# The first unit of a fused attention and recurrence block taken tile by tile, with the halo's x and recurrence behind it

## What was changed

The first unit's slots are reordered: for each of its own four tiles gate, v, k, q; then k and v of the halo. Its loads: four weights and x tiles 4, 5, 6 are asked for at the start; tile 7 behind the rotary multiply of k's tile 4, tile 3 behind that of k's tile 5, and tiles 0, 1, 2 at slots 20, 24, 28, without a wait for an earlier tile. The first table and the first v bias go to the head of SyncE's list, and each later one of the first three tables waits for one tile earlier. v of the first group waits for its own x tile alone. The halo's recurrence starts at 30.2 slots instead of 18.2, at a pitch of 1/32 of the rest.

```diff
@@ unit_slots
     out = []
+    if u == 0:
+        for j in range(4):
+            out += [("s", 0, 36, 4 + j, 0, 512), ("v", 0, 24, 1 + 4 * j, 4), ("k", 0, 12, 4 + j, 0, 512), ("q", 0, 0, 4 + j, 0, 512)]
+        return out + [("k", 0, 12, 3, 384, 128), ("v", 0, 24, 0, 1)]
     for j in range(4):
@@ schedule
-    first, pitch = 18.2, (at - 16.0) / 32
+    first, pitch = 30.2, (at - 28.0) / 32
@@ sp_program
-                    if p < NTB:
-                        sp.wait_ge(d_x[4 + p], 16)
+                    if 0 < p < NTB:
+                        sp.wait_ge(d_x[3 + p], 16)
...
                         if u:
                             sp.wait_ge(s_vk, VS[u - 1])
-                        sp.dma_start(out=vb, in_=vb_d[u]).then_inc(d_vb, 16)
-
+                            sp.dma_start(out=vb, in_=vb_d[u]).then_inc(d_vb, 16)
+
+            sp.dma_start(out=vb, in_=vb_d[0]).then_inc(d_vb, 16)
             pieces(0, 2)
@@ pe_program
+                        elif d == 1:
+                            wait_x(2048 + 128 * (tile - 1), 2048 + 128 * tile)
                         else:
                             wait_x(2048, 4096)
@@ pool_program
             load(0)
             load_x(4)
-            load(1)
-            load(2)
+            for i in range(1, 4):
+                load(i)
             load_x(5)
+            load_x(6)
...
-            nextl = 3
-
-            xnext = [6, 7, 3, 2, 1, 0]
-            xprev = {6: 4, 7: 5, 3: 6, 2: 7, 1: 3, 0: 2}
+            nextl = 4
+
+            xafter = {("k", 0, 4): 7, ("k", 0, 5): 3}
+            xslot = {20: 0, 24: 1, 28: 2}
...
-                if xnext and kind in "kqv":
-                    pool.wait_ge(d_x[xprev[xnext[0]]], 16)
-                    load_x(xnext.pop(0))
+                if n in xslot:
+                    load_x(xslot[n])
...
                     rope += 1
+                    if (kind, e[1], e[3]) in xafter:
+                        load_x(xafter[kind, e[1], e[3]])
```

## What the kernel has to compute

```python
proj = x @ w_in[l] + b_in[l]          # x: (4, 4096, 1024)
q, k, v, g_attn, u_lru, g_lru, gate_logits = jnp.split(proj, SPLIT_POINTS, axis=-1)
q = rope(...); k = rope(...)
for g, (window, dilation) in enumerate(((128, 1), (512, 4), (2048, 16))):
    o_g, lse_g = dilated_band_attention(q[:, :, g], k[:, :, g], v[:, :, g], window, dilation)
attn = (softmax of the lse over the groups, weighted sum of o_g) * jax.nn.silu(g_attn)
y_a = attn @ w_attn_proj[l]
u = causal_depthwise_conv(u_lru, conv_w[l], conv_b[l])
h = rg_lru(u, ...)                     # a linear recurrence over the positions
y_b = (h * jax.nn.silu(g_lru)) @ w_lru_proj[l]
merged = sigmoid(gA) * y_a + sigmoid(gB) * y_b
x = layer_norm(DEEPNORM_ALPHA * x + merged @ w_out[l] + b_out[l], ...)
```

## The kernel as it stood

| | |
|---|---|
| time, median of 3 runs | 1222.1 us (1218.88 to 1224.59) |
| profiled execution | 1221.19 us |
| its span, slowest of 8 cores | 1219.6 us (1211.2 to 1219.6) |
| TensorE busy | 1082.5 us (89%) |
| VectorE busy | 834.1 us (68%) |
| ScalarE busy | 571.8 us (47%) |
| GpSimd busy | 401.9 us (33%) |
| DMA moved | 135.08 MB |

### One profiled run, no edit

One profiled execution on the slowest core, in us unless ns is written; L12 is line 12 of the kernel. 1 busy time (PEld: TensorE's weight loads), 2 busy tenths in 40 slices (PEclk: granted clock), 3 DMA queues, 4 the chain that ended last, 5 costly groups with the idle time before them and its releaser, 6 DMA issues.

```text
span 1219.6 us, 24936 instructions; the slowest of 8 cores (1211.2 to 1219.6 us)
## 1 busy us (share of the span) xinstructions
PE 1082.5 (89%) x7712; PEld 554.0 (45%) x7712; DVE 834.1 (68%) x1118; ACT 571.8 (47%) x764; POOL 401.9 (33%) x513
## 2 busy tenths in 40 slices
PE   3669999997999889989899988678999999999992
PEld 1345565545474535464545553223444443444441
DVE  0245585697684695954876946877677677789678
ACT  2116555664735555626465544466555344452110
POOL 2233321222412133313132324585454443421201
PEclk9779999998999989989999998799999999999997
DMA  9994453432533234423344331999776565666623
GB/s 151 198 170 116 99 141 74 85 85 65 152 84 96 63 96 110 123 59 99 72 105 115 110 49 31 174 185 147 111 103 96 84 134 112 115 129 144 143 82 121
DMA packets 79567, 135.08 MB, mean 111 GB/s; under 512 B 10192, under 2 KB 41040, under 8 KB 79440
## 3 DMA queue, kind: packets, MB, share of 16 engines
q0 software_dynamic: 42448, 62.75, 34.4%
q1 hardware_dynamic: 36992, 70.74, 18.5%
HBM read 172.46 MB, written 8.39 MB: 148 GB/s over the span
## 4 chain that ended last, share of the span: by engine, by line
PE 64%; DVE 13%; issue 9%; DMA 8%; ACT 2%; POOL 2%; DVEq 1%; SPq 1%; POOLq 0%; ACTq 0%
PE pA L524 12%; PE pSS L524 8%; PE pT L524 6%; PE pB L524 5%; DMA s_XT<-xT 5%; PE pY L691 4%; PE pA L632 4%; PE pB L700 3%; PE pSS L557 3%; DVE s_arena L897 2%; DMA s_wbf<-s_arena 2%; PE pT L632 2%; DVE s_arena L867 2%; PE pX L681 2%; PE pA L666 2%
## 5 line engine op out<-in xcount | busy, mean ns | idle before, releaser
L1173 POOL TENSOR_TENSOR s_arena<-s_arena 128x512 f32<-128x512 bf16 (+1 forms) x120 | 158.3, 1320 | 375.7 <-ACT s_arena L764 218.7
L524 PE MATMUL pA<-s_XT,s_wbf 128*128 128x512 bf16 (+1 forms) x1000 | 240.3, 387 | 26.4 <-DMA s_XT<-xT 16.9
L1107 POOL DMA_DIRECT2D s_wbf<-win x176 | 96.3, 549 | 242.2 <-PE pA L524 91.5
L867 DVE TENSOR_TENSOR s_arena<-s_wbf,s_arena 128x512 f32<-128x512 bf16 (+1 forms) x120 | 93.4, 779 | 108.6 <-DMA s_wbf<-s_arena 105.6
L524 PEld LDWEIGHTS pA<-s_XT,s_wbf 128*128 128x128 bf16 x1000 | 96.1, 100 | 151.4 <-issue 51.2
L738 ACT ACTIVATE s_arena<-pSS 128x1024 bf16<-128x1024 f32 x96 | 98.3, 1024 | 82.1 <-PE pSS L570 81.6
L524 PE MATMUL pT<-s_XT,s_wbf 128*128 128x512 bf16 (+1 forms) x480 | 118.7, 392 | 12.2 <-DMA s_XT<-xT 5.7
L880 DVE TENSOR_TENSOR s_arena<-s_arena 128x512 bf16<-128x512 f32 (+1 forms) x120 | 108.1, 901 | 21.3 <-DVE s_arena L867 18.4
L524 PE MATMUL pSS<-s_XT,s_wbf 128*128 128x512 bf16 x512 | 120.1, 380 | 0.0
L524 PE MATMUL pB<-s_XT,s_wbf 128*128 128x512 bf16 x376 | 94.8, 397 | 9.1 <-DMA s_XT<-xT 3.9
L1144 POOL TENSOR_SCALAR s_arena<-s_CB,s_cst 128x128 bf16<-128x128 bf16 x128 | 92.1, 733 | 31.3 <-PE pB L666 18.3
(11 more groups left out here) (156 smaller groups left out, 1808.9 us busy)
## 6 DMA issues: line engine op xcount, KB each, us to landing
s_wbf<-win POOLq DMA_DIRECT2D x176, 256.0 KB, 4.9
s_arena<-tab SPq DMA_DIRECT2D x68, 512.0 KB, 4.2
s_wbf<-s_arena SPq DMA_DIRECT2D x232, 64.0 KB, 2.2
s_XT<-xT POOLq DMA_DIRECT2D x8, 1024.0 KB, 16.4
s_arena<-xres SPq DMA_DIRECT2D x16, 512.0 KB, 3.6
y<-s_arena SPq DMA_DIRECT2D x16, 512.0 KB, 2.8
s_arena<-bd POOLq DMA_DIRECT2D x40, 64.0 KB, 5.0
s_XT<-wlp POOLq DMA_DIRECT2D x8, 256.0 KB, 7.7
```

What stands on the lines that cost most here:

```text
L524: ins = pe.matmul(dst, lhsT=w[:, 128 * kc:128 * kc + 128], rhs=mov(kc), start=(kc == 0), stop=(kc == 7))
L867: dve.tensor_tensor(out=t2[:, 0:cols], in0=ks[i % NKS][:, 0:cols], in1=TB[p % NTB][:, 512 + c0:512 + c0 + cols], op=ALU.mult).then_inc(s_t ...
L1107: pool.dma_start(out=wbf[b], in_=win_d[key[0]]).then_inc(d_w[b], 16)
L1173: pool.tensor_tensor(out=t1[rope % NT1][:, 0:cols], in0=kn[rope % NKN][:, 0:cols], in1=TB[p % NTB][:, c0:c0 + cols], op=ALU.mult).then_inc ...
```

## On the chip

Run time went down by 1.5%.

The changed kernel takes 1204.65 us (1203.35 to 1205.72, 4 runs) against 1222.01 us (1218.88 to 1224.59, 4 runs) before: a ratio of 0.9852, with a 95% interval of 0.9822 to 0.9882, so 17.4 us faster. The spans of the eight cores went from 1211.2 to 1219.6 us down to 1193.5 to 1204.1 us; their mean from 1216.7 to 1197.9 us.

A forecast was written before the change was run, and what follows sets the result against it. TensorE was taken to bound the kernel where the change acts, from 80 to 230 us, and to be kept waiting by DMA up to 80.6 us. 1222 - 15 + 5 = 1212 us, range 1203 to 1222 us.

The forecast's parts named there:

- the three terms of the sum: Whole kernel: 15 us won by TensorE's earlier start, 4 us back in the second unit, 1 us back from 230 us on.
- the start: Second unit's beginning: TensorE starts for good at about 66 us instead of 80.6, so 15 us won.
- the price of the swaps beside x: Second unit: tiles 0 to 2 land beside its swaps, with two swap buffers and no halo recurrence filling gaps; 4 us back.
- the denser recurrence: From 230 us on: the halo's recurrence lies closer where VectorE already works 43.2 of 50 us; 1 us more.
- DMA holds TensorE up to 80.6 us: First 80 us: TensorE busy 39.7 us, otherwise waiting for x, then 15.34 us for a weight queued behind unneeded x tiles.
- the strongest way to the other side: Second unit runs at its swaps' pace, recurrence lengthens VectorE-bound stretches; all 15 us and more lost, 1230 us; slower: 0.11.
- Tile by tile: First unit: TensorE gets four slots per arriving x tile; the unit ends near 58 us, its last rotary near 63.

## Afterwards

### Why the prediction was right, and where its sum went wrong

The main cause is the one forecast: the halo's x tiles 0, 1 and 2, 3 MB that the first unit doesn't need, no longer land in front of the second unit's weights. With everything else of the change kept and only those three tiles asked for early again, the kernel took 1219.63 and 1220.89 us instead of 1204.65, and TensorE stood 24.6 us for a single weight that took 29.68 us to land. The forecast was 1212 us, 1203 to 1222; it came out 1204.65, near the lower end: of the three terms of the sum the start was 2.4 us too small, the price of the swaps beside x came to about 0.5 us instead of 4, and the denser recurrence gave time instead of taking 1 us.

- **DMA holds TensorE up to 80.6 us, by x tiles that the first unit doesn't need.** Right. Not said was that two waits end there almost together: on the slowest core the weight landed last, on cores 2, 3 and 4 the eviction of v by VectorE (L958) came last, which works in order behind rotaries that wait for their swaps. With the tiles moved, the wait for that eviction is all but gone, with the new slot order and with the old one (0.2 us on one core). Two readings were slightly off and moved nothing: the two 21 us pieces of the chain are the landings of tiles 5 and 7, not of 4, 5 and 6, and from 14.4 to 47.0 us a tile landed every 10.9 us, not 10.5.
- **TensorE starts for good at 66 instead of 80.6 us: 15 us won.** The time was good (65.1 to 71.2 us over the cores, mean 67.5), the difference was not. At 80.6 us the kernel before begins the second unit's first slot; at 67.5 us the changed one begins its second slot, with a slot and a scores step already done. At the same mark, the first projection behind that slot and those scores, the cores went from 84.9 to 67.5 us on average: 17.4 us. This term was 2.4 us too small.
- **What the 17.4 us are made of** was not in the forecast, which speaks of waits. Up to that mark the same 256 matmuls kept TensorE busy 44.6 us before and 36.5 us in the changed kernel, and it stood idle 40.3 and 31.0 us (means of the eight cores, with a mean granted clock of 0.82 and 0.94). So 9.3 us are shorter waits and 8.1 us are matmuls that ran faster. Eight matmuls of 512 columns took 3.57 us behind the wait that ends at 80.59 us, at a granted clock of 0.50 (the lower level, 1.2 GHz), and 1.89 us later, at 1.00 (2.4 GHz). The slowest cores, before and changed, up to the mark (TensorE's busy time is the second number behind the stretch, the granted clock the third from the end):

```profile
0.00:85.48 85.48, 44.61 (x256) 24.40 (x256) 20.80 (x37) 14.70 (x22) 24.09 (x33) 0.83 1.07 177
```

```profile
0.00:69.72 69.72, 37.49 (x256) 20.58 (x257) 20.79 (x34) 15.73 (x23) 21.60 (x29) 0.91 0.95 166
```

- **Tiles 0 to 2 land during the second unit, beside its swaps: 4 us back.** Too large by most of its size. The swaps did slow down, as forecast (5 us or more): from a median of 2.1 us (before, 85 to 125 us) to 5.4 us (changed, 70 to 110 us). But TensorE hardly waited for swaps there: in the 145 us behind the mark it stood idle 0.7 us before and 1.2 us in the changed kernel, on the mean core. The issues of the two kernels in these stretches, before first, and the changed kernel's busy time:

```profile
s_wbf<-s_arena SPq DMA_DIRECT2D x18, 64.0 KB, 2.1
```

```profile
s_XT<-xT POOLq DMA_DIRECT2D x3, 1024.0 KB, 12.9
...
s_wbf<-s_arena SPq DMA_DIRECT2D x16, 64.0 KB, 5.4
```

```profile
70.00:130.00 60.00, 59.70 (x524) 30.91 (x523) 28.64 (x41) 29.48 (x41) 23.33 (x21) 0.97 0.82 179
```

  59.70 of 60 us busy with a DMA share of 0.82: the slots and the scores of the second unit cover a swap of 5 us. That also disposes of the strongest way to the other side, a second unit at the pace of its swaps.
- **The denser recurrence costs 1 us more from 230 us on.** Wrong in sign, as far as it can be told. From the mark to the last reciprocal, which closes attention, the cores took 698.0 us before and 695.0 us in the changed kernel. With the recurrence moved alone it was 693.9 us, with the three tiles put in front again 693.7 and with the old slot order put back 694.0; with the early recurrence and the new slot order it was 696.3 us. TensorE's idle time in the first 645 us of that stretch says the same: 35.8 and 35.1 us in the two kernels with the early recurrence, 32.7 to 33.5 us in the four with the late one. So the late recurrence gave this stretch 2 to 4 us and took none. A part of that is made up for by a later mark: where the tiles stay in front, the last reciprocal comes only 1 to 2 us earlier with the late recurrence (781.0 against 782.9 us, 781.1 against 782.3). The time of the kernel with the recurrence alone rests on one execution, 1219.8 us against 1222.21 to 1224.68 us: the gain in the whole time is likely, not shown.
- **The rest of the balance.** From the last reciprocal to the end the mean core took 433.8 us before and 435.4 us after, 1.6 us given back, for a reason that was not traced. So 17.4 at the start, 3.0 won in attention, 1.6 lost behind it: 18.8 us on the mean core, 17.4 us in the time of the slowest.
- **Tile by tile.** The forecast named the slot order as part of how the early end of the first unit comes about. It isn't needed: with the old order put back the kernel took 1203.25 us (1202.41 to 1205.56), and the new order alone on the kernel before took 1221.94 us against 1222.21 to 1224.68 (ratio 0.9983, 0.9952 to 1.0015). That GpSimd stands still for no tile is not enough by itself either, since it stood still for none in the kernel that had the three tiles in front again. Whether it is needed besides stays open: no run moved the tiles and kept GpSimd's waits.

### What to carry to other kernels

When a start is bound by DMA, list what each queue holds in front of the first transfer that TensorE needs next, and move everything that isn't needed yet behind it: here three x tiles of 1 MB were worth some 16 us (1204.65 against 1219.63 and 1220.89 us), and reordering TensorE's own work while they stayed in front was worth nothing. A transfer that would starve the start can be free later, where TensorE is full. And compare two kernels at the same piece of work, not at the moment each "gets going": here that alone was a 2.4 us error.

### What the runs showed of the hardware that was not expected

- A 256 KB weight behind x tiles in the same issuing engine's queue took 29.68 us to land, against 5.90 us without them, while 64 KB swaps from SyncE's queue, in the same stretch, took a median of 6.2 us. The Trainium skill, "DMA: Bandwidth & Descriptors", section "Issuing engines are not separate DMA queues", says that issuing from several engines saves only the time that it takes to issue; here the transfers of two issuing engines differed in latency by far more. That the place in the queue decided it, and not the size, is likely but not shown.
- Asking for more at once delayed the first piece. With the first table, the v bias, a fourth weight and a third x tile all asked for at the start, x tile 4 let TensorE begin at 16.3 us instead of 14.4, and tile 5 at 29.6 us instead of 25.8 (means of the eight cores); which of the four did it was not separated. The changed kernel won in spite of that.
